# Query projection from x2 times the norm weight, its factor applied to the scores, and squares summed on VectorE

### Which function is being tuned?

```python
def rmsnorm(x, g):
    y = x32 * lax.rsqrt(jnp.mean(x32 * x32, axis=-1, keepdims=True) + EPS)
    return (y * g.astype(jnp.float32)).astype(x.dtype)

def peer(h, w_query, keys1, keys2, expert_u, expert_v):      # blocks of 128 tokens, xb
    qb = jnp.einsum('td,dc->tc', xb, w_query).reshape(TOKEN_BLOCK, N_RHEADS, 2, D_HALF)
    s1 = jnp.einsum('thd,hkd->thk', qb[:, :, 0], keys1)
    s2 = jnp.einsum('thd,hkd->thk', qb[:, :, 1], keys2)
    v1, i1 = lax.top_k(s1, TOPK)
    v2, i2 = lax.top_k(s2, TOPK)
    cand = v1[..., :, None] + v2[..., None, :]
    best, pos = lax.top_k(cand, TOPK)                        # with their indices, idx
    gate = jax.nn.softmax(best, axis=-1)
    act = jax.nn.gelu(jnp.einsum('thkd,td->thk', expert_u[idx], xb))
    return jnp.einsum('thk,thkd->td', gate * act, expert_v[idx])

xp = xp + yp                                                 # yp: the mixer, which ends in @ w_o
xp = xp + peer(rmsnorm(xp, norm_ffn[l]), *peer_w)
```

### What does the change do?

The query projection takes x2 times the norm weight, split in XF_hi and XF_lo while the output projection runs; the factor of each token, rs_tok, is the scale of the copy of its scores, which is one instruction for each of five blocks of tokens. ScalarE squares the slices into two buffers and VectorE adds them up; behind the first query tile TensorE multiplies the sum with ones, once for tokens on partitions (rs_tok) and once for rs. H_hi and H_lo are still made for expert_u: their eight splits stand on VectorE between the first eight searches. The scores lie in a ring of six instead of one buffer of 16. Moved buffers are left out of the diff where they don't matter, and so are the searches' lines in which only S_all became S_ring.

```diff
+        XF_hi, XF_lo = act_buf("xf_hi", 4, F32R), act_buf("xf_lo", 3, F32R)
+        sq_t = [put(f"sq_t{n}", [P, 2, HALF], F32, T0 + n * 2176) for n in range(2)]
+        sq_sum = put("sq_sum", [P, 2, HALF], F32, T0 + 5 * 2176)
+        rs_tok = put("rs_tok", [P, NB], F32, T0 + 6 * 2176)
...
-        keys_sb = put("keys_sb", [P, 2 * RH, NKEY], F32, R[6])
+        keys_sb = put("keys_sb", [P, 2 * RH, NKEY], F32, E0 + 51200)
+        S_ring = [put(f"s_ring{n}", [P, NB, NKEY], F32, R[7] + 2048 + (SRING - 1 - n) * NB * NKEY * 4) for n in range(SRING)]
...
@@ -848,9 +857,6 @@
             project_all(T_O, KT, H_hi, H_lo)
             project_all(T_WA, KT, S_hi, S_lo, (t_lo, KT))
             project_all(T_WO, KT, M_hi, M_lo, (t_lo, 2 * KT))
-            sum_squares(KT, pair[2], lambda k: sq_ffn[:, k, :, :])
-            pe.wait_ge(out_used, T_WQ + 2)
-
 
             def scores(i, j):
 
@@ -867,18 +873,33 @@
             pe.sem_inc(sc_done, 2)
             pe.wait_ge(keys_in, 16)
             for r in range(RING):
-                project(0, T_WQ + r, H_hi, H_lo, before=lambda k: r == 0 and pe.wait_ge(hl_made, KT + k + 1))
+                project(0, T_WQ + r, XF_hi, XF_lo, before=lambda k: r == 0 and pe.wait_ge(xl_made, KT + k + 1))
+                if r == 0:
+                    pe.wait_ge(sq_summed, 1)
+                    for b in range(NB):
+                        mm = nc.tensor.matmul(bank(6)[0:B_SIZE[b], b:b + 1],
+                                              sq_sum[:, :, :].rearrange("p a b -> p (a b)")[:, B_START[b]:B_START[b] + B_SIZE[b]],
+                                              ones[:, 0:1], start=True, stop=True)
+                    mm.then_inc(tok_done, 1)
+                    for a in range(2):
+                        mm = nc.tensor.matmul(pair[2][:, 512 * a:512 * a + HALF], ones[:, :], sq_sum[:, a, :],
+                                              start=True, stop=True)
+                    mm.then_inc(sq_used, KT)
+                if r == 1:
+                    pe.wait_ge(std_made, 2)
+                    pe.wait_ge(tok_std, 1)
                 if r:
                     scores(0, r - 1)
             with pe.Fori(1, 2 * RH // RING) as i:
                 for r in range(RING):
-                    project(i, T_WQ + r, H_hi, H_lo)
+                    project(i, T_WQ + r, XF_hi, XF_lo)
                     scores(i, r - 1)
             scores(0, 2 * RH - 1)
 
 
             pe.wait_ge(sc_used, 2 * RH + 2)
             pe.wait_ge(out_used, T_U + 2)
+            pe.wait_ge(hl_made, 2 * KT)
             for k in range(KT):
                 mm = nc.tensor.transpose(bank(1 + 2 * (k // 4))[0:NG, (k % 4) * P:(k % 4 + 1) * P], ht_g[:, k, :], ident[:, :])
                 if k % 4 == 3:
@@ -1163,46 +1184,47 @@
 
             tile_phase(T_WA, KT, step_merge)
 
-            def step_square(i, t0, r):
-                act.wait_ge(out_used, i * RING + (t0 + r + 3))
-                nc.scalar.activation(sq_ffn[:, i * RING + r, :, :], X2[:, i * RING + r, :, :],
-                                     ACT.Square).then_inc(sq_made, 1)
-
-            tile_phase(T_WO, KT, step_square)
-            std(KT, 2)
-            high_parts(KT)
-
-            def step_query(i, t0, r):
-                wait_tile(i, t0 + r)
-                act.wait_ge(sc_done, i * RING + (r + 1))
-                nc.scalar.activation(qT[r % 2][:, :, :], pv[r % 2], ACT.Copy).then_inc(out_used, 1)
-                if r:
-                    keep_scores(i, r - 1)
+            for k in range(KT):
+                weights_hi(0, T_WO + k + AHEAD)
+                act.wait_ge(out_used, T_WO + k + 3)
+                nc.scalar.activation(XF_hi[:, k, :, :], X2[:, k, :, :], ACT.Copy,
+                                     scale=vec[:, G_FFN, k:k + 1]).then_inc(xh_made, 1)
+                if k >= 2:
+                    act.wait_ge(sq_added, k - 1)
+                nc.scalar.activation(sq_t[k % 2][:, :, :], X2[:, k, :, :], ACT.Square).then_inc(sq_made, 1)
+
+            def step_query(t):
+                wait_tile(0, T_WQ + t)
+                act.wait_ge(sc_done, t + 1)
+                nc.scalar.activation(qT[t % 2][:, :, :], pv[t % 2], ACT.Copy).then_inc(out_used, 1)
+
+            def keep_scores(j):
+                act.wait_ge(sc_done, j + 3)
+                if j >= SRING:
+                    act.wait_ge(found, j - SRING + 1)
+                at = pair[2 + j % 2]
+                for b in range(NB):
+                    n = B_SIZE[b]
+                    ins = nc.scalar.activation(S_ring[j % SRING][0:n, b, :], at[0:n, b * P:(b + 1) * P], ACT.Copy,
+                                               scale=rs_tok[0:n, b:b + 1])
+                ins.then_inc(sc_used, 1)
+
+            for t in range(2 * RH):
+                weights_hi(0, T_WQ + t + AHEAD)
+                step_query(t)
+                if t == 0:
+                    act.wait_ge(tok_done, 1)
+                    nc.scalar.activation(rs_tok[:, 0:B_EXTRA], bank(6)[:, 0:B_EXTRA], ACT.Sqrt, bias=eps_col[:, 0:1], scale=1.0 / D)
+                    nc.scalar.activation(rs_tok[0:NX, B_EXTRA:NB], bank(6)[0:NX, B_EXTRA:NB], ACT.Sqrt,
+                                         bias=eps_col[0:NX, 0:1], scale=1.0 / D).then_inc(tok_std, 1)
+                    std(KT, 2)
                 else:
-                    keep_scores_before(i)
-
-            def keep_scores(i, r):
-                act.wait_ge(sc_done, i * RING + (r + 3))
-                at = pair[2 + r % 2]
-                nc.scalar.activation(S_all[:, 0:B_GATHER, i * RING + r, :],
-                                     at[:, 0:B_GATHER * P].rearrange("p (b k) -> p b k", k=NKEY), ACT.Copy)
-                for b in range(B_GATHER, NB):
-                    n = B_SIZE[b]
-                    ins = nc.scalar.activation(S_all[0:n, b, i * RING + r, :], at[0:n, b * P:(b + 1) * P], ACT.Copy)
-                ins.then_inc(sc_used, 1)
-
-            def keep_scores_before(i):
-                if not isinstance(i, int):
-                    keep_scores(i, -1)
-
-            for r in range(RING):
-                weights_hi(0, T_WQ + r + AHEAD)
-                step_query(0, T_WQ, r)
-            with act.Fori(1, 2 * RH // RING) as i:
-                for r in range(RING):
-                    weights_hi(i, T_WQ + r + AHEAD)
-                    step_query(i, T_WQ, r)
-            keep_scores(0, 2 * RH - 1)
+                    if t == 1:
+                        act.wait_ge(tok_rs, 1)
+                    keep_scores(t - 1)
+                    if t <= KT:
+                        high_parts(KT, (t - 1,))
+            keep_scores(2 * RH - 1)
 
 
             def spread_indices(k):
...
                 nc.scalar.activation(P_hi[i % 2][:, :, :], PA[i % 2][:, :, :], ACT.Copy).then_inc(p_hi_made, 1)
 
             last_dot = rows_of()[1]
+            act.wait_ge(found, 2 * RH - 4)
             for c in range(CHUNKS):
                 two = pair_of(c)
                 weights_hi(0, T_U + c + AHEAD)
@@ -1607,11 +1630,25 @@
             dve.wait_ge(out_used, T_WA + 2)
             tile_phase(T_WA, KT, step_merge)
             dve.wait_ge(xa_in, 16)
-            tile_phase(T_WO, KT, lambda i, r: nc.vector.tensor_tensor(
-                X2[:, i * RING + r, :, :], pv[r % 2], X_again[:, i * RING + r, :, :], ALU.add).then_inc(out_used, 1))
+            for k in range(KT):
+                dve.wait_ge(tile_done, T_WO + k + 1)
+                nc.vector.tensor_tensor(X2[:, k, :, :], pv[k % 2], X_again[:, k, :, :], ALU.add).then_inc(out_used, 1)
+                dve.wait_ge(xh_made, KT + k + 1)
+                nc.vector.scalar_tensor_tensor(out=XF_lo[:, k, :, :], in0=X2[:, k, :, :], scalar=vec[:, G_FFN, k:k + 1],
+                                               in1=XF_hi[:, k, :, :].bitcast(F32), op0=ALU.mult,
+                                               op1=ALU.subtract).then_inc(xl_made, 1)
+                dve.wait_ge(sq_made, KT + k + 1)
+                if k == 0:
+                    ins = nc.vector.tensor_copy(sq_sum[:, :, :], sq_t[0][:, :, :])
+                else:
+                    ins = nc.vector.tensor_tensor(sq_sum[:, :, :], sq_sum[:, :, :], sq_t[k % 2][:, :, :], ALU.add)
+                ins.then_inc(sq_added, 1)
+                dve.wait_ge(sq_added, k + 1)
+            dve.sem_inc(sq_summed, 1)
+            dve.wait_ge(tok_std, 1)
+            nc.vector.reciprocal(rs_tok[:, 0:B_EXTRA], rs_tok[:, 0:B_EXTRA])
+            nc.vector.reciprocal(rs_tok[0:NX, B_EXTRA:NB], rs_tok[0:NX, B_EXTRA:NB]).then_inc(tok_rs, 1)
             inverse(KT)
-            for k in range(KT):
-                split(X2, G_FFN, KT, k)
 
 
             def first16(j):
@@ -1620,22 +1657,25 @@
                     c = slice(8 * half, 8 * half + 8)
                     for b in range(NB):
                         n = B_SIZE[b]
-                        ins = nc.vector.max(val[b][0:n, j, c], S_all[0:n, b, j, :])
```

(32 more changed lines are left out.)

### Where does the old version spend its time?

One profiled execution on the slowest core, in us unless ns is written; L12 is line 12 of the kernel. 1 busy time (PEld: TensorE's weight loads), 2 busy tenths in 40 slices (PEclk: granted clock), 3 DMA queues, 4 the chain that ended last, 5 costly groups with the idle time before them and its releaser, 6 DMA issues.

```text
span 2092.9 us, 34655 instructions
## 1 busy us (share of the span) xinstructions
PE 2030.1 (97%) x13355; PEld 1994.2 (95%) x13355; DVE 1418.5 (68%) x2369; ACT 847.1 (40%) x1351; POOL 912.4 (44%) x537
## 2 busy tenths in 40 slices
PE   7999999999999989999999999999989999999997
PEld 7998799999999979999999999999989999999997
DVE  5403844444213168899998888886788888888885
ACT  4322421222242233455557777773333333333332
POOL 4342422343433423367765555455443444454440
PEclk9999999999999999999999999999999999999999
DMA  4220056422223312267679999999999999999992
GB/s 156 91 81 31 21 171 202 152 91 90 91 71 124 124 53 70 87 196 224 213 268 366 374 371 366 375 357 378 388 353 379 357 377 365 373 371 361 359 391 90
DMA packets 167122, 489.64 MB, mean 234 GB/s; under 512 B 16841, under 2 KB 58057, under 8 KB 165193
## 3 DMA queue, kind: packets, MB, share of 16 engines
q1 hardware_dynamic: 100168, 268.58, 35.9%
q0 software_dynamic: 46080, 167.79, 21.8%
q10 hardware_dynamic: 20736, 51.39, 6.4%
HBM read 425.59 MB, written 62.11 MB: 233 GB/s over the span
## 4 chain that ended last, share of the span: by engine, by line
PE 73%; DVE 14%; DMA 9%; issue 2%; ACT 1%; POOL 1%; DVEq 0%; SPq 0%; ACTq 0%; POOLq 0%
PE pair L642 31%; PE pair L939 18%; PE pair L918 12%; DMA w_raw<-in_wtiles 5%; PE pair L897 4%; DMA erow<-in_urows,x_idx 2%; DVE eq L1704 1%; DVE erow L1748 1%; PE pair L816 1%; PE pair L663 1%; DVE eq L1702 1%; DVE pos L1675 1%; DVE y_tok L1789 1%; PE pair L862 1%; PE pair L750 1%
## 5 line engine op out<-in xcount | busy, mean ns | idle before, releaser
L553 POOL TENSOR_TENSOR w_lo<-w_raw,w_hi 128x1024 fp32r<-128x1024 f32 x156 | 383.0, 2460 | 549.7 <-ACT w_hi L977 549.6
L918 PE MATMUL pair<-h_hi,w_hi 128*128 128x384 f32 x1024 | 356.8, 348 | 7.1 <-POOL w_lo L553 7.0
L939 PE MATMUL pair<-p_hi,w_hi 128*128 128x384 f32 x1024 | 347.4, 339 | 10.8 <-DVE p_lo L1802 10.8
L918 PE MATMUL pair<-h_lo,w_hi 128*128 128x384 f32 x1024 | 347.0, 339 | 0.0
L939 PE MATMUL pair<-p_lo,w_hi 128*128 128x384 f32 x1024 | 346.8, 339 | 0.0
L939 PE MATMUL pair<-p_hi,w_lo 128*128 128x384 f32 x1024 | 346.8, 339 | 0.0
L918 PE MATMUL pair<-h_hi,w_lo 128*128 128x384 f32 x1024 | 346.8, 339 | 0.0
L1754 DVE TENSOR_TENSOR w_lo<-w_raw,w_hi 128x1024 fp32r<-128x1024 f32 x212 | 259.0, 1222 | 112.8 <-ACT w_hi L1283 81.5
L977 ACT ACTIVATE w_hi<-w_raw 128x1024 fp32r<-128x1024 f32 x243 | 256.2, 1055 | 176.9 <-PE pair L642 118.7
L642 PE MATMUL pair<-h_hi,w_hi 128*128 128x272 f32 x1408 | 296.4, 292 | 8.9 <-DVE h_lo L1306 8.7
L613 POOL DMA_INDIRECT erow<-in_vrows,row_idx x128 | 191.1, 1493 | 248.7 <-DVE y_tok L1789 232.3
(11 more groups left out here) (330 smaller groups left out, 3306.3 us busy)
## 6 DMA issues: line engine op xcount, KB each, us to landing
w_raw<-in_wtiles SPq DMA_DIRECT2D x368, 512.0 KB, 5.7
a_scratch<-a_ring ACTq DMA_DIRECT2D x128, 192.0 KB, 5.0
g_scratch<-g_st ACTq DMA_DIRECT2D x12, 2048.0 KB, 10.7
pa<-a_scratch SPq DMA_DIRECT2D x64, 384.0 KB, 6.8
pg<-g_scratch SPq DMA_DIRECT2D x16, 1536.0 KB, 14.6
c_ring<-in_c0T SPq DMA_DIRECT2D x32, 256.0 KB, 3.1
o_cs<-cn_ring SPq DMA_DIRECT2D x32, 256.0 KB, 2.0
x_in<-in_x SPq DMA_DIRECT2D x8, 272.0 KB, 5.2
```

The lines of the kernel that those rows point to most:

```text
L553: nc.gpsimd.tensor_tensor(w_lo[r % RING][:, :, :], w_raw[r % RING][:, :, :], w_hi[r % RING][:, :, :].bitcast(F32), ALU.subtract).then_inc( ...
L918: mm = nc.tensor.matmul(out[:, 0:ND], w[r][:, k, :], flat(x_part)[:, k, 0:ND], start=(k == 0 and w is w_hi and x_part is H_hi), stop=(k == ...
L939: mm = nc.tensor.matmul(bank(d)[:, 0:ND], w[r][:, d, :], x_part[s][:, c % 2, :], start=(c == 0 and w is w_hi and x_part is P_hi), stop=(c ...
```

### What were the times without the change?

| | before |
|---|---|
| time, median of 3 runs | 2103.68 us (2099.12 to 2106.78) |
| time of the profiled execution | 2094.68 us |
| its span | 2092.9 us |
| granted clock, mean | 0.989 |
| TensorE busy | 2030.1 us (97%) |
| VectorE busy | 1418.5 us (68%) |
| ScalarE busy | 847.1 us (40%) |
| GpSimd busy | 912.4 us (44%) |
| chain that ended last | PE 73%, DVE 14%, DMA 9%, issue 2% |

### What was expected?

TensorE was taken to set the pace from the output projection's end to the expert tiles. Net 16.8 us removed, about 0.3 given back by the score copies: 2103.7 less 16.5 is 2087 us, range 2081 to 2094.

### What happened to the run time?

The kernel now needs 0.78% less time.

| | before | after |
|---|---|---|
| median of 6 runs | 2103.38 us (2099.12 to 2106.78) | 2088.35 us (2078.31 to 2095.24) |
| profiled span | 2092.9 us | 2076.6 us |
| mean granted clock | 0.989 | 0.989 |
| TensorE, VectorE, ScalarE busy | 2030.1, 1418.5, 847.1 us | 2024.3, 1428.7, 861.3 us |

The ratio is 0.9922, 95% interval 0.9894 to 0.995. A second set, 12 runs of the kernel after against 23 of before, gave 2085.11 against 2106.05 us, ratio 0.9924 (0.9894 to 0.9954). One of those 23, at 2123.11 us, counts as slow (over 1.5% above the fastest) and is left out of the ratio. A ratio given with an interval is not quite that of the two medians, which is 0.9901 in the second set.

What follows compares the result with a forecast made beforehand.

Steps and rivals of the forecast that it cites:

- The sum: From the output projection's end to the expert tiles: removed less added terms, net 16.8 us gained.
- 7.35 us of squares: On TensorE behind the output projection: the sums of squares, 7.35 us, are removed.
- 7.15 of wait: Between 737 and 750: TensorE's idle 7.15 us, while the factor and first h_lo are made, is removed.
- slow first tile: First query tile: about 10.6 us before, from about 745.5 to 756.1; 4.4 us of it removed.
- 0.9 and at most 1.23 for the sums with ones: Added behind the first query tile: four ones matmuls, 0.9 us, and per-token sums, at most 1.23.
- The last of the eight slices: At the first query tile: its split needs about 2.4 us on VectorE and ScalarE while 5.4 us of matmuls are ready.
- Copying the scores in five pieces: In the queries' score copies: gives back about 0.3 us of the gain.
- VectorE's start had to move too: Behind the queries: the chain goes on in VectorE's search and routing, so its start must move; no separate size.
- The lag of the searches: Eight splits add 1.5 us each: periods of 7.7, lag 2 us, up to 4 with links, recovered by the last eight.
- The other side: Without the pause TensorE's clock could be throttled longer: 5% over 400 us costs 20 us, ending at 2107; slower 0.02.

### Why was the prediction right?

**The main cause** of the 15 us is that TensorE no longer waits for the norm between the output projection and the queries. In the kernel before it first summed the squares of all eight slices, then stood for 7.15 us while the factor and the first slice of h were made (3.56 of them for one reciprocal on VectorE), and then got the slices of the first query tile one by one. The chain of waits of the kernel before had:

```profile
730.98 7.35 PE pair L663 x32
739.10 3.56 DVE rs L1302
```

From the projection's end to the end of the second query tile it was 31.37 us and is 14.03 (733.56 to 747.59). Up to the first transpose behind the queries 16.7 us are gained. Two single edits split them. With the start of the query tile made to wait for the norm again, in the kernel after, the stretch took 133.1 us instead of 122.3 (133.0 in a second set): 10.8 us. With the squares added on VectorE alone, in the kernel before, it took 135.4 instead of 139.0: 3.6 us. The remaining 2.3 are by difference and not by a run of their own: slices that lie ready instead of coming one by one, less what the sums per token and the copies in five pieces cost.

**The sum.** The prediction took away 7.35 us of squares, 7.15 of wait and 4.4 of a slow first tile, and added 0.9 and at most 1.23 for the sums with ones: 16.8. Measured to the end of the second tile it is 17.3: the sums took 2.05 together, and the first two query tiles 5.98 and 6.00 us instead of the 6.2 counted for each. The last of the eight slices, which the prediction put at 2.4 us beside 5.4 us of ready matmuls, was split 2.3 us after VectorE took it up (733.63 to 735.96), and TensorE had no gap. Copying the scores in five pieces was put at 0.3; TensorE waits 1.4 us for it ahead of the transposes, 0.9 before, so 0.5. The end came at 2088.35 for 2087. The stretch bears the sum out to within 0.3 us; that the total did so within 1.4 us is in part luck, since two sets of the same kernel lie 3.2 us apart (2088.35 and 2085.11) and the interval of the ratio is about 6 us to either side.

**The slow first tile.** The prediction left open why the first query tile of the kernel before took 10.6 us and not 6.2; it named a granted clock of 0.74 beside it, the mean of a window. It wasn't slow by the clock. VectorE gave one slice each 1.45 us, and the last waits of TensorE in that tile were for h_lo. TensorE's timeline in the kernel before (start, length, in brackets the idle time and its releaser):

```profile
754.11 0.52 PE L642 MATMUL pair<-h_hi,w_hi 128*128 128x272 f32 x2 [0.43 <-DVE h_lo L1306]
755.32 0.52 PE L642 MATMUL pair<-h_hi,w_hi 128*128 128x272 f32 x2 [0.20 <-DVE h_lo L1306]
```

The same kernel's windows in the pause and at the start of the tile (from and to, length, busy PE, PEld, DVE, ACT, POOL, then clock, DMA share, GB/s):

```profile
738.40:745.40 7.00, 0.00 (x0) 0.00 (x0) 5.80 (x5) 2.56 (x7) 0.00 (x0) 0.80 0.00 0
745.50:749.20 3.70, 3.70 (x16) 3.65 (x17) 3.63 (x6) 2.24 (x8) 0.00 (x0) 0.50 0.00 0
```

At level 0.50 the six matmuls of a slice took 1.36 us, still under 1.45: the low clock was hidden. With the pause put back but the slices ready, the same level showed as 8.0 us instead of 6.0. In that kernel a window of 3.8 us at the start of the tile has a clock of 0.50 with 17 matmuls, and the next window of 3.8 us 1.00 with 32, that is 1.2 and then 2.4 GHz; 0.70 to 0.80 are seen only as means of windows in which the clock changed. The Trainium skill, "TensorE: Matmul & The Clock Gate", Part 1, says that this clock gate has two states, 1.2 and 2.4 GHz (the further level that it names is one for several busy cores of a die; here one core runs). These windows agree.

**VectorE's start had to move too.** The prediction argued this from the chain, which goes on in VectorE's search and routing. It is shown: with VectorE held for 15.1 us in front of the routing and TensorE's program unchanged, the kernel took 2103.37 us, all of the gain lost. And the start did move: from the first transpose behind the queries to row_idx, the routing's list of expert rows that GpSimd's gathers wait for, it is 39.1 us before and after.

**The lag of the searches**, which the eight splits between them cause, was put at 2 to 4 us, to be recovered by the last eight searches. It was, at the upper end of that range. In the kernel after VectorE waits for scores only three times in all 16 searches, at the start and then not before 846.96, 13 periods of 7.44 us later, which is the fourteenth search (VectorE's timeline):

```profile
750.31 1.05 DVE L1660 MAX8 val<-s_ring 128x8 f32<-128x128 f32 x5 [2.90 <-ACT s_ring L1208]
...
846.96 1.05 DVE L1660 MAX8 val<-s_ring 128x8 f32<-128x128 f32 x5 [0.88 <-ACT s_ring L1208]
```

A search without a split takes about 6.4 us (the prediction had 6.2), since the fifteenth waits 1.02 of its 7.44 us: it gains 1.0 us on its period. The ninth to the thirteenth made up the lag and left 0.88, so it had been about 4.1 us, an estimate from these rows; three searches were to spare.

**The other side**, a clock throttled for longer without the pause, did not come. The mean is 0.989 in both profiles. The one window of 20 us that had 0.91 in the kernel before answers to one with 0.83 after, with TensorE busy for 16.95 us in both; over the first 130 us of the expert tiles it is 0.97 in both, before and then after:

```profile
870.00:1000.00 130.00, 123.72 (x693) 122.86 (x694) 127.07 (x428) 66.60 (x69) 86.03 (x40) 0.97 0.62 198
```

```profile
855.00:985.00 130.00, 124.93 (x703) 124.31 (x703) 126.89 (x428) 68.16 (x75) 91.59 (x40) 0.97 0.61 198
```

**What stays open.** With only the early start undone the kernel took 2103.84 and 2102.61 us in two sets, as much as before, though its trace still gains 6 of the 16.7 us between the marks. Those 6 us stand in the expert_u tiles that follow. There VectorE takes dot products with gathered expert rows (erow) and, between them, builds tables (o2a) that ScalarE scales and TensorE multiplies. In us, by profile:

| profiled run | first transpose to first p_hi | VectorE waits for gathered rows (row_idx) | TensorE waits for o2a |
|---|---|---|---|
| before | 650.6 | 20.0 | 3.4 |
| before, squares on VectorE | 659.0 | 46.5 | 5.5 |
| after | 647.1 | 13.7 | 3.1 |
| after, second profile | 659.6 | 58.4 | 9.9 |
| early start undone | 666.9 | 59.7 | 14.1 |
| early start undone, second profile | 662.3 | 61.1 | 14.3 |

The longer form came in both profiles with the early start undone, but also in one of the two of the kernel after, where TensorE's waits for o2a (total, times, longest) were in turn:

```profile
PE pair L918 <- ACT o2a L1257: 3.1, 1, 3.1
```

```profile
PE pair L918 <- ACT o2a L1257: 9.9, 6, 2.7
```

So these waits vary within one kernel. Whether they come more often without the early start, or the 6 us are noise, wasn't settled.

### What carries over to other kernels?

A factor per token that commutes with a matmul can be put on its output, and the matmul then waits for nothing but the raw rows; what this brings is the whole chain from the last raw row to the first normalised slice, plus the pacing of the first tile, and can be read from the trace as the distance between two marks. Where the work behind runs on two engines that meet again, check that both get their earlier start. Compare such marks and not the totals when runs scatter by more than the change.

### What did the runs show of the hardware and had not been expected?

Holding either engine ahead of the expert tiles costs about the whole hold: by the medians 15.1 us on VectorE cost 15 to 18, 14.5 us on TensorE 12 to 15. ScalarE, whose program visits both in a fixed order, carries a delay of the one to the other: held up by VectorE for 12.8 us it let TensorE stand for 10.6, and held up by TensorE for 18.7 us it let VectorE's row_idx come 7.5 us later.

The scatter of the totals lies partly in the streaming of the expert_u tiles. The same 400 us in the kernel before and in the kernel with the early start undone, whose first transposes lie 8 us apart (870.0 and 862.3), columns as in the windows above:

```profile
1100.00:1500.00 400.00, 399.97 (x2535) 399.68 (x2534) 335.79 (x381) 265.14 (x594) 214.00 (x132) 1.00 0.98 370
```

```profile
1100.00:1500.00 400.00, 386.31 (x2434) 382.29 (x2433) 318.86 (x364) 252.46 (x568) 207.90 (x125) 1.00 0.95 354
```

TensorE was busy for 14 us less there while the DMA engines moved 354 GB/s instead of 370. The second profile of the kernel after has 361 GB/s and 391.94 us. The slower profiles are those in which VectorE waits 58 to 61 us for gathered rows instead of 14 to 20. Whether late rows slow the tiles or slower tiles ask for rows later was not tested.
